# Two accumulation banks per tile: 576 token columns split 256 and 320, not 288 and 288

### Which function is being tuned?

```python
def swiglu(x, wi, wo):
    g, u = jnp.split(x @ wi, 2, axis=-1)
    return (jax.nn.silu(g) * u) @ wo
...
    for l in range(DEPTH):                      # DEPTH = 2
        h = h + 0.5 * swiglu(rms_norm(h, W['ffn_norm1'][l]), W['ffn1_wi'][l], W['ffn1_wo'][l])
        hn = rms_norm(h, W['mix_norm'][l])
        if l % 2 == 0:
            mix, st = even_mixer(hn, even_states[l // 2], W, l // 2)     # conv module and mLSTM
        else:
            mix, st = odd_mixer(hn, odd_past[l // 2], W, l // 2, l)      # two kinds of attention
        h = h + mix
        h = h + 0.5 * swiglu(rms_norm(h, W['ffn_norm2'][l]), W['ffn2_wi'][l], W['ffn2_wo'][l])
        gate = jax.nn.sigmoid(rms_norm(h, W['ple_norm'][l]) @ W['ple_wg'][l])
        h = h + gate * (p[l] @ W['ple_wp'][l])
    return rms_norm(h, W['final_norm']), new_even, new_odd
```

### What does the change do?

Every weight matmul of `gemm` now has 256 columns in the first bank and 320 in the second. The 256 lie at the end of the first bank and the 320 at the start of the second, so that the 576 results of a partition stand in one run across the bank boundary. The evacuations on VectorE, which read two runs of 288, read this one run, and write in the same shape. Matmuls outside `gemm` (norm sums, gates, attention) keep their split.

```diff
+CUT = 256
...
+    flat = ps[:].rearrange("p b n -> p (b n)")
+
     def unit(u):
-        return ps[:, 2 * u:2 * u + 2, 0:HALF]
+
+        o = (2 * u + 1) * 512 - CUT
+        return flat[:, o:o + T]
+
+    def piece(u, hf):
+        o = (2 * u + 1) * 512
+        return flat[:, o - CUT:o] if hf == 0 else flat[:, o:o + T - CUT]
...
                                 for hf in range(2):
-                                    x0, x1 = hf * HALF, (hf + 1) * HALF
-                                    mm = mm3(ps[:, 2 * u + hf, 0:HALF], wr[s][:, a:b], wl[s][:, a:b],
+                                    x0, x1 = (0, CUT) if hf == 0 else (CUT, T)
+                                    mm = mm3(piece(u, hf), wr[s][:, a:b], wl[s][:, a:b],
                                              r[:, x0:x1], q[:, x0:x1], k == 0, k == kn_ - 1)
...
             if scale is None:
-                ins = e.tensor_tensor(two(out), unit(u), two(R[:]), ALU.mult)
+                ins = e.tensor_tensor(out, unit(u), R[:], ALU.mult)
             else:
-                ins = e.scalar_tensor_tensor(two(out), unit(u), scale, two(R[:]), ALU.mult, ALU.mult)
+                ins = e.scalar_tensor_tensor(out, unit(u), scale, R[:], ALU.mult, ALU.mult)
...
-                    hj = h[:, bass.ds(j, 1), :].rearrange("p o (a t) -> p (o a) t", a=2)
+                    hj = h[:, bass.ds(j, 1), :].rearrange("p a t -> p (a t)")
...
-                e.tensor_tensor(two(h[:, j, :]), unit(j % 2), two(h[:, j, :]), ALU.add
+                e.tensor_tensor(h[:, j, :], unit(j % 2), h[:, j, :], ALU.add
...
-                e.tensor_tensor(two(tu[:]), unit(1), two(sg[:]), ALU.mult).then_inc(S("tile_evacuated"), 1)
+                e.tensor_tensor(tu[:], unit(1), sg[:], ALU.mult).then_inc(S("tile_evacuated"), 1)
```

### What did one profiled run look like?

One profiled execution on the slowest core, in us unless ns is written; L12 is line 12 of the kernel. 1 busy time (PEld: TensorE's weight loads), 2 busy tenths in 40 slices (PEclk: granted clock), 3 DMA queues, 4 the chain that ended last, 5 costly groups with the idle time before them and its releaser, 6 DMA issues.

```text
span 2818.5 us, 44745 instructions
## 1 busy us (share of the span) xinstructions
PE 2658.3 (94%) x18322; PEld 2484.3 (88%) x18322; DVE 928.5 (33%) x1558; ACT 826.6 (29%) x998; POOL 811.0 (29%) x206
## 2 busy tenths in 40 slices
PE   6999999897889999999999999998899799999997
PEld 6999999894589999999999999996355599999997
DVE  3211225785733211224321122212544432202234
ACT  4321223213114312223432223212343433312232
POOL 3333333220023333333333333331000033333332
PEclk9999999997789999999999999998877699999998
DMA  3222213310112122222222212323211022222122
GB/s 141 74 85 89 89 61 107 69 75 30 39 71 75 71 78 90 78 74 95 75 86 78 90 70 80 112 103 132 82 60 45 0 75 76 77 93 82 67 83 71
DMA packets 66891, 220.39 MB, mean 78 GB/s; under 512 B 14007, under 2 KB 31287, under 8 KB 51195
## 3 DMA queue, kind: packets, MB, share of 16 engines
q1 hardware_dynamic: 50448, 199.49, 20.3%
q10 hardware_dynamic: 16362, 19.81, 2.5%
HBM read 207.95 MB, written 11.33 MB: 78 GB/s over the span
## 4 chain that ended last, share of the span: by engine, by line
issue 53%; PE 31%; POOL 10%; DVE 3%; ACT 1%; POOLq 0%; DMA 0%; DVEq 0%; ACTq 0%
POOL wl L389 10%; PE ps L399 8%; PE ps L401 8%; PE ps L400 8%; PE ps L744 2%; PE ps L698 1%; PE ps L754 1%; DVE tiny L1658 1%; PE ps L673 0%; PE ps L721 0%; PE ps L720 0%; DVE rows L1652 0%; PE ps L765 0%; PE ps L775 0%; PE ps L719 0%
## 5 line engine op out<-in xcount | busy, mean ns | idle before, releaser
L389 POOL TENSOR_TENSOR wl<-raw,wr 128x2048 fp32r<-128x2048 f32 (+2 forms) x200 | 807.2, 4036 | 1978.7 <-ACT wr L806 1978.7
L399 PE MATMUL ps<-xr,wr 128*128 128x288 f32 x4096 | 1225.6, 299 | 14.6 <-DVE kT L1241 8.0
L400 PE MATMUL ps<-xl,wr 128*128 128x288 f32 x4096 | 1215.9, 297 | 0.0
L401 PE MATMUL ps<-xr,wl 128*128 128x288 f32 x4096 | 1211.4, 296 | 0.0
L399 PEld LDWEIGHTS ps<-xr,wr 128*128 128x128 f32 x4096 | 775.9, 189 | 18.6 <-issue 12.8
L401 PEld LDWEIGHTS ps<-xr,wl 128*128 128x128 f32 x4096 | 778.8, 190 | 0.0
L400 PEld LDWEIGHTS ps<-xl,wr 128*128 128x128 f32 x4096 | 777.0, 190 | 1.1
L806 ACT ACTIVATE wr<-raw 128x2048 fp32r<-128x2048 f32 (+1 forms) x200 | 351.8, 1759 | 369.6 <-PE ps L401 296.3
L400 PE MATMUL ps<-hl,wr 128*128 128x288 f32 x1408 | 415.3, 295 | 0.0
L401 PE MATMUL ps<-hr,wl 128*128 128x288 f32 x1408 | 415.0, 295 | 0.0
L399 PE MATMUL ps<-hr,wr 128*128 128x288 f32 x1408 | 413.2, 293 | 0.0
(11 more groups left out here) (305 smaller groups left out, 1757.5 us busy)
## 6 DMA issues: line engine op xcount, KB each, us to landing
raw<-in_up SPq DMA_DIRECT2D x88, 1024.0 KB, 4.8
raw<-in_down SPq DMA_DIRECT2D x32, 768.0 KB, 4.3
raw<-in_mixin SPq DMA_DIRECT2D x24, 1024.0 KB, 4.8
raw<-in_down SPq DMA_DIRECT2D x32, 640.0 KB, 3.8
raw<-in_ple SPq DMA_DIRECT2D x16, 640.0 KB, 3.8
raw<-in_mixout SPq DMA_DIRECT2D x8, 1024.0 KB, 4.9
kc<-in_kc SPq DMA_DIRECT2D x32, 256.0 KB, 3.5
vc<-in_vc SPq DMA_DIRECT2D x32, 256.0 KB, 3.6
```

What stands on the lines that cost most here:

```text
L389: e.tensor_tensor(wl[s][:, 0:p.width], raw[s][:, 0:p.width], wr[s][:, 0:p.width].bitcast(F32), ALU.subtract).then_inc(S(f"w_split{s}"), 1)
L399: e.matmul(out, wrt, xrt, start=first, stop=False)
L400: e.matmul(out, wrt, xlt, start=False, stop=False)
L401: return e.matmul(out, wlt, xrt, start=False, stop=last)
```

### What were the times without the change?

| | before |
|---|---|
| time, median of 3 runs | 2809.83 us (2806.58 to 2815.65) |
| profiled execution, span | 2818.5 us |
| PE busy | 2658.3 us (94%), 18322 records |
| PEld busy (weight load, overlaps PE) | 2484.3 us (88%) |
| DVE busy | 928.5 us (33%) |
| ACT busy | 826.6 us (29%) |
| POOL busy | 811.0 us (29%) |
| chain that ended last | issue 53%, PE 31%, POOL 10%, DVE 3% |

### What happened to the run time?

The edit hardly moved the run time (-0.22%).

| | before | after |
|---|---|---|
| median of 20 runs | 2810.9 us (2801.59 to 2816.14) | 2803.75 us (2795.97 to 2812.36) |
| ratio | | 0.9978, 95% interval 0.9968 to 0.9987 |
| profiled execution, span | 2818.5 us | 2805.2 us |
| PE busy | 2658.3 us | 2651.5 us |
| DVE busy | 928.5 us | 921.3 us |

The kernel is 0.22% faster by the ratio, 7.15 us by the medians. The two profiled executions differ by 13.3 us, nearly twice as much, so part of their difference is not the change's.

A forecast was written before the change was run, and what follows sets the result against it. TensorE, busy 94% of the span, was taken to bound the kernel, with VectorE's evacuations hidden; a pair stays at 120.0 + 146.7 = 266.7 ns on about 8,350 pairs, so 2808 us, range 2690 to 2870.

The forecast's parts named there:

- forecast of no change: Whole kernel: 2808 us predicted, with chance 0.46 of staying within 0.3%.
- The pitch is what counts, and 13.3 ns of it come with each matmul over the streaming: Weight matmuls on TensorE: 133.3 ns each, 120.0 streaming plus 13.3 that comes per matmul or grows with its columns.
- Then nothing moves on about 8,350 pairs: Weight matmul pairs: 120.0 + 146.7 = 266.7 ns after the change, as before.
- The 131.3 ns: Pitch with a stationary operand of only 36 columns, taken to show that the weight load doesn't set the pitch.
- If 288 were rounded up to 320, 220 us would be gained: Weight matmul pairs: 240 ns, 26.7 ns less each, about 2587 us; chance of faster by over 0.3% was 0.30.
- The strongest way to slower is a weight load that binds the 256-column piece: Weight matmuls: load binds, 13.3 ns more a pair, 111 us, about 2920 us; chance of slower was 0.24.
- the forecast's slow case: Binding weight load: short piece stays at 133 ns, long one pays 146.7, about 2920 us; chance of slower 0.24.
- The estimate of about 110 ns: Load of 128 weight columns, from a 57 ns pitch at 64 columns; close under the 256-column piece's 120 ns.
- One run of 576 leaves the evacuation's 757 ns: Evacuations on VectorE: reading one run instead of two of 288 should keep 757 ns, hidden behind TensorE anyway.

### Why the forecast of no change was right, and which step of it missed

**The main cause of the measured 0.22%.** Unequal pieces of the 576 token columns let some phases settle into a shorter rhythm of weight matmuls. A weight product issues, for each block of 128 input features (one k), six matmuls, three for each piece. With pieces of 288 and 288 these six took 800.0 ns in every up phase (the first product of a feed-forward, done in two chunks); with 256 and 320 they took 793.4 ns in the second up chunks of the last three feed-forwards. A loop turn of 192 matmuls went from 25.60 to 25.39 us, a chunk from 127.87 to 126.80 us. That is 3 x 1.07 = 3.2 us. In the two ple phases (the gated product at the end of a layer) the mean k at the full clock went from 798.6 to 795.0 ns, about 0.3 us each. Together that is 3.8 us of the 7.15 us between the medians.

That the cut is what does it is shown: with the results in one run and one-run evacuations but the cut put back to 288 and 288 the kernel took 2811.03 us against 2810.63 (ratio 1.0003, 0.9988 to 1.0017), and all its up turns were 25.60 us. With 272 and 304 the rhythm was short in all up phases and the time 2788.48 us (0.9919, 0.9902 to 0.9936).

**The rest goes with the clock, and isn't traced to a cause.** Some phases start at half the full clock and get the full one back within their first four k. The two traces differ in when, both ways. The two ple phases are 1.37 and 1.21 us shorter in all, 2.0 us of it by an earlier full clock; the glu phase (the first part of the even mixer's input projection) is 1.47 us longer and one first up chunk 1.05 us longer, by a later one. So between these two traces the phase starts give nothing net. Windows from the start of the first ple phase, kernel before and kernel after (us, PE, PEld, DVE, ACT and POOL busy, granted clock, DMA share, GB/s):

```profile
1276.00:1290.00 14.00, 14.00 (x91) 13.84 (x90) 8.68 (x7) 6.99 (x7) 2.93 (x1) 0.85 0.28 89
```

```profile
1267.70:1281.70 14.00, 14.00 (x100) 13.86 (x99) 8.68 (x7) 7.54 (x7) 3.47 (x2) 0.93 0.27 89
```

At 0.85 against 0.93 of the full clock TensorE has 91 against 100 matmuls in the same 14 us. From the start of the glu phase it is the other way, again before and after:

```profile
459.90:467.90 8.00, 8.00 (x56) 7.85 (x55) 6.37 (x4) 5.02 (x5) 2.79 (x1) 0.92 0.72 128
```

```profile
459.50:467.50 8.00, 8.00 (x45) 7.86 (x44) 6.38 (x4) 5.02 (x5) 2.78 (x1) 0.71 0.70 123
```

The three traces with 288 and 288 have ple phases of 65.9 to 66.0 us and glu phases of 51.3 to 51.8; the three with 256 and 320 columns 64.5 to 64.9 and 51.9 to 53.3. Why the full clock comes back at another time there was not tried.

**"The pitch is what counts, and 13.3 ns of it come with each matmul over the streaming": right in the old rhythm, as a mean.** In the phases that kept the old rhythm the mean spacing is 119 ns for 256 columns (streaming 106.7) and 147.7 ns for 320 (133.3), 267 ns for one of each as forecast. With pieces of 128 and 448 columns, the second and third 448-column matmuls took 203 and 199 ns (streaming 186.7). In the short rhythm the excess is not the same for each: the three 256-column matmuls of a k took 112.5, 116.7 and 118.3 ns, 6 to 12 ns over streaming, the 320-column ones 148.3 to 149.3, 15 to 16 ns over it. The Trainium skill, "TensorE: Matmul & The Clock Gate", section "Back-to-back issue gap", gives N / 2.4 + 2.5 ns for an isolated matmul; in this stream, which loads weights for each matmul, the mean excess over a k is 12.2 or 13.3 ns, and the measurement decides. At the lower clock level the excess is absent: from 1276 to 1280 us in the kernel before, at a granted clock of 0.50, 288 columns come every 240 ns, which is 288 at 1.2 GHz.

**"Then nothing moves on about 8,350 pairs": missed.** A pair is one matmul of each piece, and the forecast took 25.60 us for a turn of 192 matmuls in one phase, 133.3 ns each, as the cost of the matmul form everywhere. It is a rhythm that a phase settles in, and there are two. The kernel before showed it: its down phases (the second product of a feed-forward), with the same shapes, ran at 132.2 ns. Its chain of waits in order of time, a down phase of the second feed-forward, where a loop turn has 144 matmuls (start us, us, what):

```profile
1033.71 3.50 POOL wl L389
...
1052.75 3.50 POOL wl L389
```

That is 19.04 us / 144 = 132.2 ns, or 793 ns for six. The 131.3 ns that the forecast read from matmuls of 288 columns with a 36-column weight was 2 ns below its 133.3 as well. Down phases gained nothing from the change (76.13 and 76.12 us in the first feed-forward), because they had the short rhythm already. The forecast of 2808 us was 4.25 us above the 2803.75 measured, and the shorter rhythm takes off the 3.8 us named above.

That the time stayed within 0.3% all the same is partly luck. It rests on how few phases changed their rhythm with 256 and 320 columns. The reasoning would have forecast no change for 272 and 304 too, and that kernel took 0.81% less.

**"If 288 were rounded up to 320, 220 us would be gained": refuted.** That case had 240 ns a pair, 120 ns a matmul. The turn of an up phase with 256 and 320 is 25.60 or 25.39 us, not 192 x 120 = 23.04 us.

**"The strongest way to slower is a weight load that binds the 256-column piece": refuted for 256, real below it.** The fear was that a 128-column load, put at about 110 ns, holds the 256-column matmul up. Its three matmuls of a k took 112.5, 116.7 and 118.3 ns in the chunks with the short rhythm, less than the 120 ns that were forecast. With pieces of 128 and 448 columns the load does bind: from the start of the second and of the third 128-column matmul to the next start it is 111 to 112 ns instead of about 67 (53.3 of streaming and the 13.3), and the kernel took 3182.89 us in one run. Where it binds, the short matmul comes at the load's own spacing, not at the 133 ns that the forecast's slow case had. The estimate of about 110 ns, from the spacing of matmuls with a 64-column load, was good to 2 ns. The Trainium skill, "TensorE: Matmul & The Clock Gate", section "LDWEIGHTS (loading the stationary operand)", has a load at its columns over 1.2 GHz, an estimate of 107 ns here; the spacing lies 4 to 5 ns above it.

**"One run of 576 leaves the evacuation's 757 ns": right,** 758 ns after, where VectorE reads the results as one run instead of two of 288.

**What the two profiles show and the change didn't do.** 8.15 us of the 13.3 us between the profiled executions lie in the kv phase (part of the mixer's input projection), where a tensor_scalar of VectorE took 4.87 us behind GpSimd's subtraction in one and 0.50 us ahead of it in the other. The kernel before with two waits that keep them apart took 2807.34 us, ratio 0.9994 (0.9982 to 1.0006), and of six executions profiled without the waits, one of each kernel, only the one of the kernel before had the collision: that isn't where the median gained. The changed kernel with the same waits took 2799.04 us (0.9958), 8.3 us less than the kernel before with them, so the gain is there without the collision. Part of the 8.3 us is clock: at a mean granted clock of 0.944 the two took 2806.43 and 2810.4 to 2813.47 us, at 0.948 2796.44 to 2799.39 and 2803.2, so 4 to 7 us at equal clock.

The clock is what the spread goes with. With 288 and 288 in one run the eight executions at 0.944 took 2809.8 to 2813.0 us, two at 0.947 2804.1 and 2805.1, one at 0.951 2798.1. One place of it is the stretch of the mixer between the qo phase (the last part of its input projection) and the output projection. The stretch from the start of one to the start of the other took 196.4 us in the kernel before and after, but 190.6 us in the execution of the 288 and 288 kernel with one run. The windows view of these stretches, kernel before and then that kernel:

```profile
594.00:791.00 197.00, 159.32 (x722) 121.60 (x722) 133.08 (x289) 45.09 (x76) 18.46 (x4) 0.76 0.12 42
```

```profile
583.00:774.00 191.00, 152.97 (x723) 115.62 (x721) 132.74 (x287) 45.09 (x76) 18.42 (x4) 0.79 0.12 43
```

The same 722 or so matmuls, a granted clock of 0.76 against 0.79, and 6 us: nearly as much as the whole effect of the change.

**What stays open.** What the 6.6 ns between the rhythms are, and what puts a phase in one or the other. The order of the pieces doesn't decide it (320 and 256: 126.82 us a chunk), nor do multiples of 64 columns (272 and 304: 126.79 us). Some first up chunks went either way with the same cut: in the very first the full-clock k took 800.0 ns with 256 and 320 (the chunk 155.61 us), and 793 ns in the kernel with the two waits added (153.51 us). How much of the 0.8% of 272 and 304 is the rhythm is also open in part. Against the 288 and 288 kernel with one run its profiled span is 15.8 us shorter: 8.4 us of that are the eight up phases together, and 5.7 us the attention stretch, with no weight matmul in it (307.7 against 313.4 us). At equal granted clock, 0.951, it took 2788.25 and 2788.41 us against 2797.4 for the kernel before, so about 9 of the 24 us between the medians are left; why all four of its executions had so high a clock is not known.

### What carries over to other kernels?

Read the pitch of a matmul stream in several phases before calling it the cost of a shape: two phases with the same shapes and two pitches (133.3 and 132.2 ns here) are a sign that there may be something to win without a change of work. Here pieces of a stream could be unequal at no cost while the shorter one's own time stayed above the spacing of the weight load (111 to 112 ns for 128 columns; 256 was the shortest piece tried above it), and slightly unequal ones (272 and 304) were the best of those measured; a piece of 128 columns lost the difference. For effects of a few us, find where single executions scatter (here the clock and a collision of two engines), compare executions with the same mean granted clock, and read the phase that the change touches, not the two spans.

### What did the runs show of the hardware?

- A tensor_scalar on VectorE with its operands in SBUF, 4 partitions by 576, took 0.50 us when it began 0.21 us ahead of GpSimd's subtraction, and 4.87 us when it began 0.06 us behind one of 4.62 us: it ended 0.31 us after that did. A wait that started GpSimd after it brought it back to 0.50 us. A tensor_tensor of 128 by 288 with two SBUF inputs (wgl<-wgraw,wgr) was held in the same way, 4.64 us in the kernel before, and ended 0.32 us after GpSimd's subtraction. The evacuations, with one input in PSUM and one in SBUF, weren't held: about a hundred began during a subtraction and took 752 to 759 ns like the others. The Trainium skill, "GPSIMD Engine Reference", section "8. Key points", says that GpSimd shares its SBUF interfaces with VectorE and contends with VectorE instructions in a two-port mode or with two SBUF inputs; the trace agrees that the second kind contends (4.64 us), and doesn't tell which kind the tensor_scalar is.
- The stream of fp32r matmuls with a 128-column weight load each has a mean excess of 12.2 or 13.3 ns over the streaming time at the full clock (288 columns) and none at the lower level (240 ns at a granted clock of 0.50). Single spacings lie from 6 ns (112.5 ns for 256 columns) to 16 ns over it (149.3 ns for 320).
- The same stream has two steady rhythms, 800.0 and 793.4 ns for six matmuls, each held over whole phases.
- Below the weight load's spacing a shorter piece brings nothing: the second and third of three 128-column matmuls took 111 to 112 ns each; the first took 60 ns, and the 448-column one behind them 255 ns instead of about 200.
